# Loads ahead of the attention in another order, and the layer norm's inverse from 88 rows

## The chip, the cores and the metric

The kernel runs on the 8 cores of one Trainium2 chip, each with its own inputs and no exchange between them. A core has five engines that run side by side and meet only at semaphores: TensorE (PE) for products, VectorE (DVE), ScalarE (ACT), GpSimd (POOL), and SyncE (SP), whose queue here only issues DMA loads and stores. POOL issues DMAs too, in a queue of its own. The time of an execution is that of the slowest core, in microseconds of device time.

## What is computed

One layer over 2048 prompt tokens and 8 new tokens for each of 8 samples. Two mixers work on the same input projection, are gated, concatenated, projected, and normalised. The reference, cut:

```python
qa, ka, va, ga, qb, fb, ib, gb = _project(x, w_in)
for window, dil in ((128, 1), (512, 4), (2048, 16)):      # 8 heads x 64, T5 bias by distance
    o, l = _dilated_prompt_cfg(qa, ka, va, rel_bias, window, dil)
    ...
attn = _combine_by_denominator(outs, lses)                # the three merged by their denominators
o_b, S = _hgrn2(qb, fb, ib, S0, lb, ...)                  # gated linear recurrence, 4 heads, 128x128 states
...
z = (ALPHA * x + jnp.einsum('bte,ed->btd', mix, w_out)).astype(jnp.float32)
mu = jnp.mean(z, axis=-1, keepdims=True)
var = jnp.mean(jnp.square(z - mu), axis=-1, keepdims=True)
y = (z - mu) * lax.rsqrt(var + NORM_EPS) * ln_g + ln_b
```

The new tokens do the same against a cache of 2048 keys and values and a recurrent state. Outputs are y, the windows of keys and values, and the states.

## The kernel before, in words

A core owns 256 prompt tokens (every second one of a quarter) and the 8 tokens of one sample, so 264 columns (`OWN`), with channels on the partitions: z is 8 tiles (`KD`) of 128 channels x 264 tokens.

**Projections** (`group`, until about 420 us). `plan()` writes the order of all projection groups by hand; PE works them off, ACT evacuates, DVE and POOL split inputs into a rounded part and a rest. The last groups are those of the values (V) and then of the keys (K) of the last tokens. `NGR` is the number of groups: a wait for `group_done >= NGR` is a wait for the last product of the projections. POOL writes the values to DRAM (`vrow`) as they come.

**Attention** (lines 857, 1123 and 1492: the loop `for u in range(NP + 2)` on PE, ACT and DVE). There are 8 units u: pair g = u // 2 of heads (`NG` = 4 groups) and block B = u % 2 of 128 tokens; n = 2u + x numbers the heads. One step u runs `scores(u)`, `turn(2u-2)`, `values(u-2)`, `turn(2u-1)` on PE, so the units are in different stages at once. DVE's `lowest(n)` adds the bias to the scores and finds their minimum (`p_done`), ACT's `exponential(n)` follows, PE's `turn` transposes, DVE's `keep_turned_keys` (`pt_done`) and ACT's `keep_quarter_keys` copy from PSUM, PE's `values(u)` multiplies by the values, DVE's `finish` scales. `scores(u)` waits until both minima of the unit before are taken; `turn(n)` waits until the copies of the turn before are done. In between stand the attention over the cache (`cache_scores(0..2)` in steps 2 and 3, each after DVE's `cache_lowest` of the part before, which needs `sbias`; `cache_turn`, `cache_values`), and the rounding of the output weights: ACT's `round_out_weights(n)` in steps 3, 4, 6, 7, 8, then POOL's `rest_of_out_weights(n)`. DVE's `rest_of_outputs(b)` makes the rest part of HGRN2's gated output; `project_b`, in step 8, is its first reader.

The bias of a group lies in `strip`, three buffers of [128, 2, 768], loaded from DRAM by 12 DMAs a group (`load_bias(g)`, line 1720). POOL's `mask_bias(g)` adds the core's key mask and makes `bias0`, the bias of block 0. The values of a group are `vd` (dilation 1), `v16` (dilation 16), both loaded by `load_values(g)`, and `v4` (dilation 4, two DMAs by `load_quarter_values(g)`), in two buffers each. `load_cache` loads the cache: lower keys `klow` and lower values `vlow`, 2 MB each, then the upper parts, 1 MB together.

All these buffers share memory with the projections' inputs, laid out by hand (`overlay`). So a load waits until what lay there has been read: `v4` lies where projection inputs lie until the last group, and waits for `NGR`. z lies where bias strips lie; its load waits for 12 minima.

**SP's queue**, in order, from 375 us: the strips of groups 0, 1, 2 (36 DMAs); `klow`, `vlow` (after the last V group); a wait until all values are in DRAM; `vd`, `v16` of groups 0 and 1; the sample's state out; `v4` of group 0 (after `NGR`); the cache's upper part; `v4` of group 1; `w_out` 0; the strips of group 3; `w_out` 1; the values of group 2; and so on.

**Output and layer norm.** `project_b` and `project_a` give 8 tiles each; DVE's `keep_b` and `keep_a` add them to z. ACT squares each tile, DVE adds tiles and squares up (`add_tile`), and PE's `add_channels` multiplies the two sums by a [128, 128] matrix of 1/1024, which leaves mean and mean square of each token in every partition. Then, all on 128 x 264: ACT squares the mean, DVE subtracts, ACT takes the root, DVE the reciprocal, POOL makes one Newton step of four operations, DVE multiplies z tile pair by tile pair, and ACT scales each tile by gain and shift (line 1075). SP stores two tiles at a time.

Of the kernel before, what the change touches and what calls it, by code (L numbers as in the profile page):

```python
# [32 lines left out]
OWN = NT + NOWN  # L33
HA, DA = 8, 64
# [197 lines left out]
def build(nc, a, o):  # L232
# [15 lines left out]
    with ExitStack() as whole:  # L248
# [9 lines left out]
        def overlay(side, *sets):  # L258

            made, room = [], 0  # L260
            for buffers in sets:
# [21 lines left out]
        lng, lnb, warm = sb("lng", [P, KD]), sb("lnb", [P, KD]), sb("warm", [P, 1])  # L283
# [18 lines left out]
            qp, qz, kmask, prob, probT, v4, vd, v16, strip, bias0, S0, khnS), (_, z, sums, sq, inv, var, step), (_, expand_r) = overlay(  # L302
# [6 lines left out]
             ("v4", [P, 2, 2, NBLK, P], F32),  # L309
             ("vd", [P, 2, NDENSE // P, P], F32), ("v16", [P, 2, NCLS, P], F32),  # L310
             ("strip", [P, 3, 2, UW], F32), ("bias0", [P, 2, UW], F32), ("S0", [P, HB, DB], F32), ("khnS", [P, DB], F32)],
            [("till_bias", [P, 2 * KD * (XWIDE + OWN) + K4 + 2 * NDENSE + 2 * NCLS * P + 2 * UW], F32),
             ("z", [P, KD, OWN], F32), ("sums", [P, 2, OWN], F32), ("sq", [P, 2, OWN], F32), ("inv", [P, OWN], F32), ("var", [P, OWN], F32), ("step", [P, OWN], F32)],
# [10 lines left out]
            [("wout", [P, KD, 2, D], F32R)])  # L324
        fd, v = (fdv[:, n * HB * QUARTER:(n + 1) * HB * QUARTER] for n in range(2))
# [33 lines left out]
        sq_kept, sum_done, st_sum, st_step, rstd_done, zc_done, zn_done, yg_done = sems(  # L359
            "y", "sq_kept", "sum_done", "st_sum", "st_step", "rstd_done", "zc_done", "zn_done", "yg_done")  # L360
# [81 lines left out]
        MEAN, SQUARE = 7, 4  # L442
# [4 lines left out]
        with nc.Block() as block:  # L447
            @block.tensor
            def _(pe):
# [443 lines left out]
                add_channels()  # L893

            @block.scalar
            def _(act):
# [170 lines left out]
                def square_channels(j):  # L1067
                    act.wait_ge(z_kept, j + 1)
                    if j >= 2:
                        act.wait_ge(sum_done, 2 * max(j - 2, 1))  # L1070
                    nc.scalar.activation(sq[:, j % 2], z[:, j], ACT.Square).then_inc(sq_kept, 1)
# [86 lines left out]
                act.wait_ge(st_sum, 1)  # L1158
                nc.scalar.activation(inv[:], banks[:, MEAN, 0:OWN], ACT.Square).then_inc(st_step, 1)
                act.wait_ge(st_step, 2)  # L1160
                nc.scalar.activation(inv[:], var[:], ACT.Sqrt).then_inc(st_step, 1)
                for j in range(KD):
                    scale_channels(j)

            @block.vector
            def _(dve):
# [153 lines left out]
                def lowest(n):  # L1320
# [3 lines left out]
                    if n >= 4:  # L1324
# [3 lines left out]
                                                   strip[:, g % 3, x] if B else bias0[:, x], -SCALE, 3e38, ALU.add, ALU.min, low[:, n:n + 1]).then_inc(p_done, 1)  # L1328
# [90 lines left out]
                def add_tile(j):  # L1419
                    dve.wait_ge(z_kept, j + 1)  # L1420
                    dve.wait_ge(sq_kept, j + 1)
                    if j >= 2:
                        dve.wait_ge(sum_done, 2 * (j - 1))
# [452 lines left out]
```

## Time and profile before

| | us |
|---|---|
| median of 3 runs | 534.29 (531.81 to 536.29) |
| the profiled execution | 533.58 |
| its span, slowest core (core 0) | 531.7 |
| spans of the 8 cores | 526.7 to 531.7 |
| PE busy | 491.7 (92%) |
| DVE, ACT, POOL busy | 223.4, 172.7, 107.9 |

The profile is of one execution. Times count from the span's start. Most views are of core 0, the slowest; some of core 1 or 3, which is then said. In a timeline row, the first number is the start, the second the length, both in us; "x4" counts merged instructions; in brackets stand the idle time of the engine just before and what ended it.

### The profile page before, as it was taken

Reading aid. Unit: us, or ns where it says so; the run is one execution under the profiler, and the core shown is the slowest. Engines: PE = TensorE matmul, PEld = TensorE weight load, DVE = VectorE, ACT = ScalarE, POOL = GpSimd, SP = SyncE. Lnnn points to the kernel's source line nnn. Section 1 sums busy time; section 2 is a strip of 40 time slices with the busy share of each in tenths; the row PEclk is TensorE's granted clock in tenths of the full one; section 3 lists DMA queues with packets and bytes.
Section 4 is the critical chain, followed back from the end, with each engine's and each line's share of the span. In section 5 each row is a group of like instructions: output and inputs, shape, how many; then the busy total and the mean of one; then the engine's idle time right before and its main releaser. Section 6 shows DMA issues by size and latency. Waiting matters only on the chain.

```text
span 531.7 us, 9897 instructions; the slowest of 8 cores (526.7 to 531.7 us)
## 1 busy us (share of the span) xinstructions
PE 491.7 (92%) x4198; PEld 430.8 (81%) x4198; DVE 223.4 (42%) x424; ACT 172.7 (32%) x341; POOL 107.9 (20%) x133
## 2 busy tenths in 40 slices
PE   2997999999999999999999999999999849999980
PEld 2996899897898989989799788998789626778980
DVE  3675525234352351224468453210200263655555
ACT  4642323113131242324451022310521441646223
POOL 1035230000003111110001000000203581248601
PEclk9999999999999999999999999999999986999996
DMA  7882490212128765448461130200437995563502
GB/s 197 245 245 99 141 210 21 80 60 79 55 50 167 176 166 141 130 126 243 122 225 33 41 91 21 100 1 20 139 141 234 247 191 176 170 199 130 81 1 81
DMA packets 37951, 67.49 MB, mean 127 GB/s; under 512 B 6822, under 2 KB 21942, under 8 KB 37524
## 3 DMA queue, kind: packets, MB, share of 16 engines
q1 hardware_dynamic: 30836, 52.27, 33.8%
q0 software_dynamic: 5968, 14.44, 11.4%
q8 instruction: 33, 0.54, 0.5%
q10 hardware_dynamic: 1104, 0.15, 0.2%
q14 instruction: 10, 0.08, 0.1%
HBM read 61.82 MB, written 15.11 MB: 145 GB/s over the span
## 4 chain that ended last, share of the span: by engine, by line
PE 74%; SPq 10%; DVE 5%; DMA 4%; ACT 2%; issue 2%; POOL 2%; ACTq 1%; DVEq 0%; POOLq 0%
PE banks L467 27%; PE banks L478 25%; SPq L1730 5%; SPq L1736 3%; PE banks L777 2%; PE banks L794 2%; DMA v<-vrow 2%; PE banks L534 2%; PE banks L695 1%; PE banks L555 1%; PE banks L671 1%; PE banks L690 1%; SPq L1737 1%; DMA raw<-in_w_f 1%; POOL W L1560 1%
## 5 line engine op out<-in xcount | busy, mean ns | idle before, releaser
L467 PE MATMUL banks<-X,W 128*128 128x256 f32 (+2 forms) x1248 | 158.2, 287 | 9.9 <-DVE W L1174 9.9
L467 PEld LDWEIGHTS banks<-X,W 128*128 128x128 f32 x1248 | 154.6, 191 | 11.2 <-DVE W L1174 10.1
L478 PE MATMUL banks<-W,X 128*128 128x512 f32 (+1 forms) x648 | 156.2, 397 | 3.4 <-POOL W L1560 3.4
L478 PEld LDWEIGHTS banks<-W,X 128*128 128x128 f32 (+1 forms) x648 | 118.7, 186 | 33.3 <-POOL W L1560 4.7
L1174 DVE TENSOR_TENSOR X<-raw,X 128x512 fp32r<-128x512 f32 (+2 forms) x45 | 30.8, 704 | 113.5 <-ACT X L904 113.5
L467 PE MATMUL banks<-Xo,Wo 128*128 128x264 f32 x384 | 49.6, 285 | 0.0
L467 PEld LDWEIGHTS banks<-Xo,Wo 128*128 128x128 f32 x384 | 48.1, 188 | 1.7 <-issue 1.0
L1174 DVE TENSOR_TENSOR Wo<-raw,Wo 128x1024 fp32r<-128x1024 f32 x15 | 19.7, 1312 | 43.6 <-ACT Wo L904 43.6
L938 ACT ACTIVATE fdv<-banks 128x512 f32<-128x512 f32 x16 | 9.6, 598 | 74.9 <-PE banks L478 74.9
L904 ACT ACTIVATE X<-raw 128x512 fp32r<-128x512 f32 (+2 forms) x45 | 27.6, 637 | 11.5 <-DMA raw<-in_x_kv 11.2
L1601 POOL TENSOR_TENSOR wout<-raw,wout 128x1024 fp32r<-128x1024 f32 x8 | 19.3, 2488 | 31.6 <-ACT wout L1035 31.6
L974 ACT ACTIVATE vst<-banks 128x512 f32<-128x512 f32 (+1 forms) x11 | 6.6, 597 | 56.7 <-PE banks L478 56.7
L1581 POOL DMA_DIRECT2D vrow<-vst x11 | 6.1, 557 | 90.1 <-ACT vst L974 90.0
L925 ACT ACTIVATE fb<-banks 128x512 f32<-128x512 f32 x12 | 7.2, 596 | 47.1 <-PE banks L467 42.3
L1174 DVE TENSOR_TENSOR W<-raw,W 128x1024 fp32r<-128x1024 f32 x12 | 14.6, 1224 | 13.5 <-ACT W L904 13.5
L1214 DVE TENSOR_TENSOR_SCAN E<-fb 128x256 f32<-128x256 f32 x24 | 17.4, 766 | 0.4
L1635 POOL DMA_DIRECT2D bias_vec<-fdv x2 | 1.0, 522 | 81.1 <-DVE fdv L1194 81.1
L904 ACT ACTIVATE W<-raw 128x1024 fp32r<-128x1024 f32 x14 | 14.8, 1056 | 6.9 <-DMA raw<-in_w_f 3.9
L904 ACT ACTIVATE Wo<-raw 128x1024 fp32r<-128x1024 f32 x15 | 15.9, 1058 | 1.3 <-DMA raw<-in_w_o 1.3
L1018 ACT ACTIVATE prob<-prob,low 128x768 f32<-128x768 f32 x16 | 14.9, 933 | 3.7 <-DVE low L1327 3.7
L1555 POOL TENSOR_TENSOR own_gb<-own_gb,sgm 128x264 f32<-128x264 f32 x4 | 3.8, 944 | 58.3 <-ACT own_gb L934 58.3
L1025 ACT ACTIVATE probT<-banks 128x256 f32<-128x256 f32 x16 | 6.1, 382 | 28.9 <-PE banks L674 28.8
(247 smaller groups left out, 624.6 us busy)
## 6 DMA issues: line engine op xcount, KB each, us to landing
raw<-in_w_o SPq DMA_DIRECT2D x15, 512.0 KB, 5.4
raw<-in_x_win SPq DMA_DIRECT2D x21, 256.0 KB, 3.4
raw<-in_x_kv SPq DMA_DIRECT2D x16, 256.0 KB, 2.8
raw<-in_w_out SPq DMA_DIRECT2D x8, 512.0 KB, 6.5
out_vwin_s<-in_cache_v POOLq DMA_DIRECT2D x8, 510.0 KB, 12.1
vrow<-vst POOLq DMA_DIRECT2D x10, 256.0 KB, 2.5
raw<-in_w_f SPq DMA_DIRECT2D x4, 512.0 KB, 5.5
out_kwin_s<-in_cache_kT POOLq DMA_DIRECT2D x8, 256.0 KB, 4.8
```

The source lines that it names most:

```text
L467: mm = pe.matmul(out, w[wp][:, k], X[:, xp, k, c0:c0 + n], start=(k == 0 and m == 0), stop=(k == KD - 1 and m == 2))
L478: mm = pe.matmul(out, X[:, xp, k, c0:c0 + m], rows_of(wp, k), start=(k == 0 and n == 0), stop=(k == KD - 1 and n == 2))
L534: mm = pe.matmul(banks[:, 5, c], khn[:, t, c], v[:, 2 * (s % 2) + t, c], start=(t == 0), stop=(t == 1))
L777: mm = pe.matmul(out, wout[:, k, wp, j * P:(j + 1) * P], x[:, k - 4], start=(k == 4 and m == 0), stop=(k == KD - 1 and m == 2))
L794: mm = pe.matmul(out, wout[:, k, wp, j * P:(j + 1) * P], x[:, k], start=(k == 0 and m == 0), stop=(k == 3 and m == 2))
L904: nc.scalar.activation(hi, r, ACT.Copy).then_inc(hi_done, 1)
L1018: nc.scalar.activation(prob[:, n % 4], prob[:, n % 4], ACT.Exp, bias=low[:, n:n + 1], scale=-1.0, accum_out=den[:, n:n + 1]).then_inc(e_do ...
L1174: tt(lo, r, hi.bitcast(F32), ALU.subtract).then_inc(split_done, 1)
L1214: ins = nc.vector.tensor_tensor_scan(E[:, h, 1:], fb[:, h], fb[:, h], 1.0, ALU.mult, ALU.min)
L1601: ptt(wout[:, k, 1], raw[:, n % RAW], wout[:, k, 0].bitcast(F32), ALU.subtract).then_inc(wo_lo, 1)
L1730: sp.dma_start(strip[rows, u, x, c0:c0 + n], src).then_inc(strip_landed[u], 16)
L1736: sp.dma_start(vd[:, u], vrow[DENSE0:T, w].rearrange("(n p) d -> p n d", p=P)).then_inc(v_landed[u], 16)
```

## The change

Memory. The three strips become three buffers; that of group 2 takes the place of `v4`, which moves to where projection inputs are no longer read; z moves to the place of the strip of group 1 and of `bias0`, and its load waits for 14 minima.

SP's queue. After the strips of groups 0 and 1: `klow`; the values of group 0 with `v4` (no wait for `NGR`); `vlow`; the values of group 1 with `v4`; the sample's state; the cache's upper part (after `NGR`); the strips of group 2; then `w_out` 0 and on as before.

Layer norm. DVE first ends all sums, in an order that has the tiles' sum ready ahead of the squares'. PE spreads only the mean to all partitions. For the variance it multiplies the sums as stationary operand, 88 tokens at a time, by one column of `ones`, so that mean and mean square lie as 3 columns in 88 rows. DVE works out the variance there in three small instructions, POOL raises it to the power -0.5, and PE spreads the result to all partitions by three products (the column broadcast, times the identity). The root on ACT, the reciprocal, and the Newton step go. Centring runs while the inverse is made. ACT scales five tiles, DVE three.

Rests. `rest_of_outputs(0)`, `(1)` and `(NBLK)` move on DVE from steps 1 and 2 to step 4, behind `rest_of_attention(1)`.

```diff
-             ("v4", [P, 2, 2, NBLK, P], F32),
-             ("vd", [P, 2, NDENSE // P, P], F32), ("v16", [P, 2, NCLS, P], F32),
-             ("strip", [P, 3, 2, UW], F32), ("bias0", [P, 2, UW], F32), ...
+             ("strip2", [P, 2, UW], F32),
+             ("v4", [P, 2, 2, NBLK, P], F32), ("vd", ...), ("v16", ...),
+             ("strip0", [P, 2, UW], F32), ("strip1", [P, 2, UW], F32), ("bias0", [P, 2, UW], F32), ...
...
                 def add_channels():
-                    pe.wait_ge(sum_done, 2 * (KD - 2))
                     pe.wait_ge(ones_set, 1)
-                    for n, bank in enumerate((MEAN, SQUARE)):
-                        pe.matmul(banks[:, bank, 0:OWN], ones[:], sums[:, n], start=True, stop=False)
                     pe.wait_ge(z_kept, KD)
-                    pe.matmul(banks[:, MEAN, 0:OWN], ones[:], z[:, KD - 1], start=False, stop=True).then_inc(st_sum, 1)
-                    pe.wait_ge(sq_kept, KD)
-                    pe.matmul(banks[:, SQUARE, 0:OWN], ones[:], sq[:, (KD - 1) % 2], start=False, stop=True).then_inc(st_sum, 1)
+                    pe.wait_ge(sum_done, KD - 1)
+                    pe.matmul(banks[:, MEAN, 0:OWN], ones[:], sums[:, 0], start=True, stop=True).then_inc(mean_spread, 1)
+                    for n in range(2):
+                        if n == 1:
+                            pe.wait_ge(square_done, KD - 1)
+                        for t, cols in enumerate(token_blocks):
+                            mm = pe.matmul(banks[0:ROWS, STATS, 4 * n + t:4 * n + t + 1], sums[:, n, cols], ones[:, 0:1], start=True, stop=True)
+                    mm.then_inc(st_sum, 1)
+
+                def spread_inverse():
+                    pe.wait_ge(rstd_done, 1)
+                    for t, cols in enumerate(token_blocks):
+                        mm = pe.matmul(banks[:, INVERSE, cols], inv[:, 0, t:t + 1].to_broadcast([ROWS, P]), ident[0:ROWS, 0:ROWS],
+                                       start=True, stop=True)
+                    mm.then_inc(st_spread, 1)
...
-                nc.scalar.activation(warm[:], lbs[:, 1, 0:1], ACT.Sqrt)
                 for j in range(KD):
                     square_channels(j)
...
-                for j in range(KD):
+                for j in range(5):
                     scale_channels(j)
...
                     if u == 1:
-                        rest_of_outputs(0)
-                        rest_of_outputs(1)
                         gate_outputs(NBLK)
-                    if u == 2:
-                        rest_of_outputs(NBLK)
...
                     if u >= 3:
                         rest_of_attention(u - 3)
+                    if u == 4:
+                        rest_of_outputs(0)
+                        rest_of_outputs(1)
+                        rest_of_outputs(NBLK)
...
+                keep_a(KD - 1)
+                add_tile(KD - 2)
+                add_tile(KD - 1)
+                add_square(KD - 2)
+                add_square(KD - 1)
+                centre(0)
+                find_variance()
+                for n in range(1, KD // 2):
                     centre(n)
-                    if n == 0:
-                        invert_deviation()
                 for n in range(KD // 2):
                     normalise(n)
+                for j in range(5, KD):
+                    scale_channels(j)
...
-                ptt(step[:], inv[:], inv[:], ALU.mult).then_inc(rstd_done, 1)
...
+                pool.wait_ge(st_step, 3)
+                ptt(inv[:, 0], inv[:, 1], half[0:ROWS, 0:3], ALU.pow).then_inc(rstd_done, 1)
...
                     if g >= 2:
                         sp.wait_ge(pv_done, 2 * (g - 1))
-                    else:
-                        sp.wait_ge(group_done, NGR)
...
                 load_bias(0)
                 load_bias(1)
-                load_bias(2)
-                load_cache(True)
+                load_cache(0)
                 for u in range(2):
                     sp.wait_ge(vst_free[u], 16 * (7 - 2 * u))
                 load_values(0)
+                load_quarter_values(0)
+                load_cache(1)
                 load_values(1)
+                load_quarter_values(1)
                 sp.wait_ge(ss_done, 1)
                 sp.dma_start(o["hgrn_s"].rearrange("h k v -> k h v"), S0[:]).then_inc(stored, 16)
-                load_quarter_values(0)
-                load_cache(False)
-                load_quarter_values(1)
+                load_cache(2)
+                load_bias(2)
                 load_out_weights(0)
                 load_bias(3)
...
-                sp.wait_ge(p_done, 12)
+                sp.wait_ge(p_done, 14)
```

## Rows read from the trace of the kernel before

**Rows 1.** List of cores: span, mean granted clock of TensorE.

```profile
core 0: 531.7 us, clock 0.978
core 1: 529.1 us, clock 0.983
...
core 3: 527.7 us, clock 0.988
```

**Rows 2.** Timeline of PE on core 0 (start, length, line, operation).

```profile
420.30 0.92 PE L648 MATMUL banks<-kden,qp 64*128 64x384 f32 x4
...
439.44 1.55 PE L690 MATMUL banks<-probT,vd 128*64 128x128 f32 x12 [4.79 <-DMA v<-vrow]
...
447.24 0.97 PE L648 MATMUL banks<-kden,qp 64*128 64x384 f32 x4
...
474.71 0.88 PE L690 MATMUL banks<-probT,vd 128*64 128x128 f32 x12
```

**Rows 3.** Timeline of SP's DMA queue on core 0.

```profile
375.32 27.34 SPq L1730 DMA_DIRECT2D strip<-bias_rep  x36
...
409.27 13.47 SPq L1736 DMA_DIRECT2D vd<-vrow  x1
...
426.91 1.68 SPq L1747 DMA_DIRECT2D v<-vrow  x2
...
433.33 13.97 SPq L1730 DMA_DIRECT2D strip<-bias_rep  x12
```

**Rows 4.** Windows on core 0: busy us by engine, granted clock, DMA share, GB/s.

```profile
440.00:450.00 10.00, 10.00 (x126) 6.51 (x122) 2.57 (x6) 0.38 (x1) 0.41 (x1) 0.63 0.58 170
```

**Rows 5.** Timeline of PE on core 3.

```profile
423.28 0.92 PE L648 MATMUL banks<-kden,qp 64*128 64x384 f32 x4
...
435.95 0.63 PE L671 MATMUL banks<-ident,prob 128*128 128x128 f32 x4 [1.59 <-issue]
...
442.22 0.92 PE L648 MATMUL banks<-kden,qp 64*128 64x384 f32 x4
...
446.90 1.06 PE L720 MATMUL banks<-klow,qb_s 128*32 128x512 f32 x8 [1.77 <-DVE smn L1376]
```

**Rows 6.** Timeline of DVE on core 3.

```profile
446.14 0.69 DVE L1376 CUSTOM_DVE_ANT_1 sprob<-banks,sbias 128x512 f32<-128x512 f32 x1 [5.46 <-DMA sbias<-bias_rep_s]
```

**Rows 7.** Timelines of DVE and ACT on core 0, the end.

```profile
515.08 0.43 DVE L1417 TENSOR_TENSOR z<-banks,z 128x264 f32<-128x264 f32 x1 [0.35 <-PE banks L794]
...
524.02 2.56 DVE L1444 TENSOR_TENSOR z<-z,inv 128x528 f32<-128x528 f32 x4 [1.09 <-POOL inv L1713]
...
524.76 4.09 ACT L1075 ACTIVATE z<-z,lnb,lng 128x264 f32<-128x264 f32 x8 [5.49 <-DVE z L1444]
```

**Rows 8.** Source view of line 1747 (the loads of `v4`), core 0.

```profile
DMA to landing us min/median/max: 4.0/6.1/11.5
```

**Rows 9.** Timeline of DVE on core 0, step 1.

```profile
429.13 3.36 DVE L1406 TENSOR_TENSOR mlo_b<-own_gb,mhi_b 128x512 fp32r<-128x512 f32 x2
```

**Rows 10.** Waits of PE on core 1, 395 to 450: us, times, longest.

```profile
PE banks L720 <- DVE smn L1376: 1.3, 1, 1.3
PE banks L671 <- issue: 0.9, 1, 0.9
```

**Rows 11.** Source view of line 1767 (the loads of `w_out`), core 0.

```profile
DMA to landing us min/median/max: 3.5/6.5/12.1
```

**Rows 12.** Timeline of ACT on core 0, step 4.

```profile
463.00 1.04 ACT L1035 ACTIVATE wout<-raw 128x1024 fp32r<-128x1024 f32 x1
```

**Rows 13.** Timeline of POOL on core 0: its powers by -0.5.

```profile
382.07 1.69 POOL L1609 TENSOR_TENSOR rs<-rs,half 128x8 f32<-128x8 f32 x1
...
423.32 0.58 POOL L1609 TENSOR_TENSOR rs<-rs,half 128x1 f32<-128x1 f32 x1
```

**Rows 14.** Timeline of PE on core 1.

```profile
427.81 1.65 PE L648 MATMUL banks<-kden,qp 64*128 64x384 f32 x4 [3.51 <-DVE low L1327]
```

More of the change, by code:

```diff
@@ L301, in build @@
         (X0, X1, Xo, Wo, fdv), (_, vst, kd3, qd, at, khn3), (
-            qp, qz, kmask, prob, probT, v4, vd, v16, strip, bias0, S0, khnS), (_, z, sums, sq, inv, var, step), (_, expand_r) = overlay(
+            qp, qz, kmask, prob, probT, strip2, v4, vd, v16, strip0, strip1, bias0, S0, khnS), (_, z, sums, sq, stats, inv), (_, expand_r) = overlay(
             "left",
@@ L308, in build @@
             [("qp", [P, NG, NBLK, P], F32), ("qz", [P, NG, NBLK, 4, 48], F32), ("kmask", [P, UW], F32), ("prob", [P, 4, UW], F32), ("probT", [P, 3, UW], F32),
-             ("v4", [P, 2, 2, NBLK, P], F32),
-             ("vd", [P, 2, NDENSE // P, P], F32), ("v16", [P, 2, NCLS, P], F32),
-             ("strip", [P, 3, 2, UW], F32), ("bias0", [P, 2, UW], F32), ("S0", [P, HB, DB], F32), ("khnS", [P, DB], F32)],
-            [("till_bias", [P, 2 * KD * (XWIDE + OWN) + K4 + 2 * NDENSE + 2 * NCLS * P + 2 * UW], F32),
-             ("z", [P, KD, OWN], F32), ("sums", [P, 2, OWN], F32), ("sq", [P, 2, OWN], F32), ("inv", [P, OWN], F32), ("var", [P, OWN], F32), ("step", [P, OWN], F32)],
+             ("strip2", [P, 2, UW], F32),
+             ("v4", [P, 2, 2, NBLK, P], F32), ("vd", [P, 2, NDENSE // P, P], F32), ("v16", [P, 2, NCLS, P], F32),
+             ("strip0", [P, 2, UW], F32), ("strip1", [P, 2, UW], F32), ("bias0", [P, 2, UW], F32), ("S0", [P, HB, DB], F32), ("khnS", [P, DB], F32)],
+            [("till_strip", [P, NG * NBLK * (P + 4 * 48) + 12 * UW + 4 * NBLK * P + 2 * NDENSE + 2 * NCLS * P], F32),
+             ("z", [P, KD, OWN], F32), ("sums", [P, 2, OWN], F32), ("sq", [P, 2, OWN], F32), ("stats", [ROWS, 2, 3], F32), ("inv", [ROWS, 2, 3], F32)],
             [("till_fdv", [P, 2 * KD * (XWIDE + 2 * OWN) + 2 * KD * P], F32), ("expand_r", [P, HALF], F32R)])
@@ L324, in build @@
             [("wout", [P, KD, 2, D], F32R)])
+        strips = (strip0, strip1, strip2)
         fd, v = (fdv[:, n * HB * QUARTER:(n + 1) * HB * QUARTER] for n in range(2))
@@ L441, in build @@
         za_banks = (6, 7, 4, 5, 1, 2, 3, 6)
-        MEAN, SQUARE = 7, 4
+        MEAN, STATS, INVERSE = 7, 4, 5
+        token_blocks = [slice(n * ROWS, (n + 1) * ROWS) for n in range(3)]
         def block_cols(b):
@@ L1327, in lowest @@
                     nc.vector.tensor_tensor_reduce(prob[:, n % 4], banks[:, 2 + 2 * x:4 + 2 * x].rearrange("p a n -> p (a n)")[:, 0:UW],
-                                                   strip[:, g % 3, x] if B else bias0[:, x], -SCALE, 3e38, ALU.add, ALU.min, low[:, n:n + 1]).then_inc(p_done, 1)
+                                                   (strips[g % 3] if B else bias0)[:, x], -SCALE, 3e38, ALU.add, ALU.min, low[:, n:n + 1]).then_inc(p_done, 1)
                 def keep_turned_keys(n):
@@ L1532, in _ @@
                 keep_a(0)
-                for j in range(1, KD):
+                for j in range(1, KD - 1):
                     keep_a(j)
@@ L1536, in _ @@
                         add_tile(j - 1)
-                spread_variance()
-                for n in range(KD // 2):
+                        add_square(j - 1)
+                keep_a(KD - 1)
[6 more added lines that the diff above has]
+                for n in range(1, KD // 2):
                     centre(n)
-                    if n == 0:
-                        invert_deviation()
                 for n in range(KD // 2):
                     normalise(n)
+                for j in range(5, KD):
+                    scale_channels(j)
             @block.gpsimd
@@ L1585, in mask_bias @@
                 def mask_bias(g):
-                    two = strip[:, g % 3]
+                    two = strips[g % 3]
                     wide = lambda c0, n: kmask[:, c0:c0 + n].unsqueeze(1).to_broadcast([P, 2, n])
@@ L1729, in load_bias @@
                                 src = bass.AP(tensor=rep.tensor, offset=(2 * g + x) * LT + base, ap=[[L - qc, 4], [L - qm, 16], [1, n]])
-                                sp.dma_start(strip[rows, u, x, c0:c0 + n], src).then_inc(strip_landed[u], 16)
+                                sp.dma_start(strips[u][rows, x, c0:c0 + n], src).then_inc(strip_landed[u], 16)
                 def load_values(g):
```

63 lines of the change are left out of this document (33 added, 30 removed).

## The prediction

> **What bounds the kernel now.** I read the list of cores first: the slowest core sets the time, core 0 with 531.7 us, while cores 1 and 3 end at 529.1 and 527.7 [rows 1]. So a gain on core 0 alone is worth 2.6 us at most, and each term below is asked of several cores. TensorE (PE) is busy 92% of the span, so the places to look at are its idle stretches, in the waits and the timeline.
>
> The first lies at the head of the attention: on core 0 PE stands 4.79 us for `v<-vrow`, the dilation 4 values [rows 2]. The timeline of SP's queue shows why [rows 3]: 36 strip loads take 27.34 us, then the cache and the first values go out, the second `vd` is held 13.47 us behind what is queued, and only at 426.91 do the dilation 4 values leave. After the idle time PE is granted 0.63 of its clock from 440 to 450 [rows 4], a mean of its two levels of 1.2 and 2.4 GHz. From the first scores (420.30) to those of the fourth step (447.24) core 0 needs 26.94 us [rows 2], core 3 only 18.94 (423.28 to 442.22) [rows 5]. Core 3 has no wait for these values; its step 3 waits for another load: VectorE (DVE) stood 5.46 us for `sbias`, the cache's bias, which POOL loads [rows 6].
>
> The second place is the end. DVE adds PE's last product to the last tile at 515.08, and 16.62 us pass to the end of the span: sums, root and reciprocal, four POOL steps, four products by the inverse, eight scalings in a row on ScalarE (ACT), the store [rows 7].
>
> **The change part by part.** *Values first.* Group 2's strips leave the head of the queue: 12 x 0.76 = 9.1 us less ahead of the cache [rows 3]. The value loads then go out no later than they did: `vd` and `v16` had left by 409.27, and with 1.68 for the dilation 4 pair that follows now, all have left by 411. With the slowest landing seen of that line, 11.5 [rows 8], they are in by 422.5. PE asks for them at 434.65 (439.44 less the 4.79), or 432.6 with the next part's gain. The wait goes, with some 10 us to spare; if that cover were gone, it would return one for one.
>
> *Two rests moved.* In step 1 `rest_of_outputs` holds DVE for 3.36 us [rows 9] ahead of `keep_turned_keys(1)`, and PE's turn of step 2 waits: 1.59 on core 3 [rows 5], 0.9 on core 1 [rows 10]. This wait goes. In step 4 the three instructions stand behind `rest_of_attention(1)` and before `lowest(10)`; behind that minimum wait the exponential and PE's scores of step 6. Ends: nothing (PE has the values of step 3 in hand meanwhile) and 3.4 (all of it on the path). I take 0.7, near the lower end, because of that work of PE.
>
> *What core 0 then does.* Its head becomes core 3's without the rests: 18.94 - 1.59 = 17.35 us in place of 26.94, so 9.6 less.
>
> *Next to be late: the cache's bias.* `cache_lowest(0)` in step 2 needs `sbias`; behind it on DVE stand the minima of step 3, and behind those PE's second scores over the cache. On core 3 it came 22.9 us after the first scores (446.14) and cost PE 1.77 [rows 5, 6], on core 1 it cost 1.3 [rows 10]. POOL issues it as before. Ends: it lands as before (nothing won), or in time, which gives back the 1.77 and the 1.3. I take it in time: 768 KB of strips and the held-up values no longer travel with it. The Trainium skill ("DMA: Bandwidth & Descriptors", section "Queues, rings and completion order") says that each DMA engine takes turns between queues, packet by packet. By that rule POOL's load moves at its turns whenever SP's queue holds anything, whatever SP's order, and the sum would be the first rival's.
>
> *Loads moved behind.* Group 2's strips, `w_out` 0, group 3's strips, `w_out` 1 and the values of group 2 now follow the last projection's wait, at 420.0. The cache's upper half takes about 3.0 (6.4 between 426.91 and 433.33, less two value pairs). 24 strips at 0.76 to 1.16 (13.97 / 12, under load) put `w_out` 1 at 441.3 to 451.0; with 3.5 to 12.1 for its landing [rows 11] it is in at 444.8 to 463.1. ACT rounds it at 463.00 [rows 12], now 453.4: cost 0 to 9.7. With the cache's 4 MB sent before, I take the fast issue, and 0. The values of group 2 need up to 5.9 us of SP (19.3 from 409.27 to the end of the pair at 428.59, less the hold of 13.47): out by 447 to 457, in by 453 to 469, wanted at 474.71 - 9.6 = 465.1 [rows 2]: 0 to 3.7, taken 0. z's load waits for the minima of step 6 rather than 5; from there to its first use in step 8 lie about one and a half steps of 6.9 us (447.24 to 474.71 are four), 10.3, against a landing of up to 12: 0 to 1.7, taken 0. The table load for the root goes from ACT; it lay beside PE's last projections: 0.
>
> *The end.* Counted from 515.08 [rows 7]. Keeping the tile and four adds of 264 columns, 0.43 each: +2.1. The mean's product runs beside them. The first centring takes 0.64 (2.56 / 4), and the three products of the squares run under it: +2.8. Copy and two small steps over 88 rows, each between 0 and 0.43, taken 0.2: +3.4. The power on POOL over three columns lies between 0.58 (one column) and 1.69 (eight) [rows 13]; by columns 0.9: +4.3. Three spreading products are not in the trace: below them lies 0, above them the 0.92 of a group of four score products, 1.65 on core 1 at the lower clock [rows 5, 14]. Taken 0.5: +4.8. The other three centrings, from +3.3, end at +5.2 and hide that path by 0.4; power and products at their upper ends would cost 1.5. Normalising 4 x 0.64: +7.8. Three scalings on DVE at 0.43: +9.1, while ACT's five (4.09 / 8 = 0.51 each, from +5.9) end at +8.5. From the last scaling to the end 2.85 as before (528.85 to 531.7): +11.95. Before 16.62: the end gains 4.7 (3.2 to 5.5).
>
> **The sum.** By cores, head, end and moved rests:
> core 0: 531.7 - 9.6 - 4.7 + 0.7 = 518.1; core 3: 527.7 - 1.6 - 1.8 - 4.7 + 0.7 = 520.3; core 1: 529.1 - 0.9 - 1.3 - 4.7 + 0.7 = 522.9. Core 1 is last because its second scores waited 3.51 us for DVE's first minima and then ran at the lower clock (1.65 in place of 0.92, 0.7 on that group alone) [rows 14]; without such a delay it would be some 2 us earlier. I take 522.0, between. The profiled execution took 533.58, 1.88 outside the span: 523.9. That is 1.8% below it, and 1.9% below the median of the runs, 534.29, which lies 0.7 above it.
>
> **The rivals.** (1) `sbias` takes the values' place. If it lands as long after the first scores as on core 3, the moved rests win nothing at the head either. Core 1 gets 529.1 - 4.7 + 0.7 = 525.1; core 0 420.30 + 22.9 + (531.7 - 447.24) - 4.7 + 0.7 = 523.7, with 3 us of delay as core 1 had, some 525. So 525.1 + 1.9 = 527. For it: the 5.46 us. Against: less is queued then.
> (2) The moved strips make `w_out` 1 or group 2's values late by 1 to 7 us: 525 to 531, middle 527. For it: 1.16 us a strip under load. Against: that load held the cache's 4 MB.
> (3) The change doesn't do what it says: the values are late as before, since the cache's lower keys (2 MB) stand ahead of them still. Only the end is won: 533.58 - 4.7 = 528.9. Against: the 10 us to spare.
> (4) Slower. The values of group 2 leave SP last. If they are held as the second `vd` was, 19.3 us in all [rows 3], from 451.5 they have left at 470.8 and land 11.5 later, 482.3, 17.2 after PE asks: 523.9 + 17.2 = 541.1. It decides from a landing at 475.5, 10.4 after 465.1. Against: no 2 MB load stands ahead of them.
>
> **How the numbers follow.** Forecast 0.52 (519.5 to 526), first rival 0.22, second 0.12, third 0.06, slower 0.04, below 519 0.04. The range 519.0 to 529.0 leaves out the slower case, the fastest, and a part of (2) and (3), some 0.14. A measurement of this kernel tells about 1% from no change; 1% below the median is 528.9. Faster: 0.52 + 0.04 + 0.22, three quarters of (2) and a little of (3), 0.88; same 0.08; slower 0.04.
>
> **What would show it.** No wait of PE for `v<-vrow`; 17 to 18 us from first to fourth scores on core 0; no wait of the cache's minimum for `sbias` over 1 us; `w_out` 1 rounded without a wait for its load; some 12 us from the last kept tile to the end, the power about 0.9. It is wrong if a wait for a load of several microseconds stands again in PE's or DVE's rows between 425 and 470, or if the end takes over 13.5.

## The result, and the profile after

The changed kernel took 528.3 us (median of 4 runs, 526.1 to 531.7), the kernel before, run beside it, 534.1: ratio 0.9899, 95% interval 0.9864 to 0.9933. A later set of 6 runs (`changed_again`) gave 527.8 and 0.9912 [0.9879, 0.9946]. So the change makes the kernel about 1% faster. That is 4.4 us above the forecast of 523.9 and also above the band of 519.5 to 526 that stood for the forecast itself; the stated range of 519 to 529 holds it because it had room for the rivals. A few executions in which one die's cores ran longer at a lower granted clock are left out of every number here and below.

| us | before | after | forecast |
|---|---|---|---|
| median of the runs | 534.1 | 528.3 | 523.9 |
| span of the slowest core, profiled execution | 531.7 | 527.1 | 522.0 |
| first to fourth scores, core 0 | 26.94 | 20.74 (17.65 in the second profile) | 17.35 |
| first to fourth scores, mean of the cores | 23.6 | 19.6 (17.9) | |
| sixth to seventh scores, mean of the cores | 7.7 | 9.8 (9.9) | 7.7 + 0.7 |
| last kept tile to the end, mean of the cores | 16.5 | 13.25 (13.44) | 11.95 |

List of cores after (the rows that answer to [rows 1]); the slowest is now core 2:

```profile
core 0: 526.4 us, clock 0.980
core 1: 522.3 us, clock 0.984
core 2: 527.1 us, clock 0.987
core 3: 525.9 us, clock 0.984
core 4: 524.7 us, clock 0.986
```

Timeline of PE on core 0 after, the scores of the first four and of the sixth and seventh step, and the wait between the last two; it answers to [rows 2] (dots mark rows left out):

```profile
421.77 0.92 PE L651 MATMUL banks<-kden,qp 64*128 64x384 f32 x4
...
427.27 1.65 PE L651 MATMUL banks<-kden,qp 64*128 64x384 f32 x4 [3.39 <-DVE low L1335]
...
434.49 1.65 PE L651 MATMUL banks<-kden,qp 64*128 64x384 f32 x4
...
442.51 0.92 PE L651 MATMUL banks<-kden,qp 64*128 64x384 f32 x4
...
456.28 0.92 PE L651 MATMUL banks<-kden,qp 64*128 64x384 f32 x4
...
464.58 1.12 PE L736 MATMUL banks<-ident,sprob 128*128 128x128 f32 x4 [2.53 <-ACT sprobT L1059]
...
467.47 0.92 PE L651 MATMUL banks<-kden,qp 64*128 64x384 f32 x4
```

The wait for `v<-vrow` is gone, on core 0 and on every other core. Two other waits have grown on this core: the one before the second scores is 3.39 us where it was 2.09, and in step 5, where no such wait stood, PE waits 2.53 us for the turned probabilities of the cache that ACT copies. The seventh scores follow the sixth by 11.19 us; before it was 8.13 there (461.06 to 469.19).

**The wait in step 5.** DVE, POOL and ACT on core 0 around it, their timelines one after another:

```profile
458.56 3.55 DVE L1414 TENSOR_TENSOR mlo_b<-own_gb,mhi_b 128x512 fp32r<-128x512 f32 x3
462.03 0.94 DVE L1335 CUSTOM_DVE_ANT_0 prob<-banks,strip 128x768 f32<-128x768 f32 x1
...
459.35 2.71 POOL L1625 TENSOR_TENSOR wout<-raw,wout 128x1024 fp32r<-128x1024 f32 x1 [5.70 <-ACT wout L1048]
...
458.22 1.06 ACT L1048 ACTIVATE wout<-raw 128x1024 fp32r<-128x1024 f32 x1
...
463.02 0.94 ACT L1031 ACTIVATE prob<-prob,low 128x768 f32<-128x768 f32 x1 [3.41 <-DVE low L1335]
```

The three moved rests take 3.55 us, while POOL takes the rest of `w_out` 1 beside them. Behind the rests stand the minimum of step 5 (462.03), behind that ACT's exponential, behind that the copies for which PE waits. On core 2, where POOL came later, the same three took 1.39. By the source view of line 1414 two of the instructions on core 0 take 0.69, as they do alone; the third and last, the smallest (32 columns), took 2.35 and ended when POOL did, at 462.1. POOL's operation, 2.38 where it ran alone, started in the second of the three and took 2.71. The Trainium skill ("SBUF — State Buffer", section "SBUF: two separate sides") calls the port that VectorE and GpSimd share an exclusive lock: an operation of VectorE with two inputs from the memory and one of GpSimd that reads the memory block each other for a whole instruction. These rows agree: the third rest ended with POOL's operation. So the engines of this kernel don't meet at semaphores alone.

**The wait before the second scores.** PE on core 4, then POOL's first masked bias there, then the landing of the key mask (last column):

```profile
430.39 1.65 PE L651 MATMUL banks<-kden,qp 64*128 64x384 f32 x4 [6.58 <-DVE low L1335]
...
425.09 1.80 POOL L1615 TENSOR_TENSOR bias<-strip,kmask 128x768 f32<-128x768 f32 x1 [10.56 <-DMA kmask<-in_kmask]
...
kmask<-in_kmask POOLq DMA_DIRECT2D x1, 384.0 KB, 16.5
```

PE waits for a minimum, DVE for the biased strip, POOL for the mask. It landed 9.6 to 16.5 us after its issue in this profile. PE's wait is 2.1 on the cores where it took up to 11.9, and more where it took 12.9 to 16.5; so some 12 us is what this path bore in this profile.

**The end**, core 2: timelines of DVE, then of POOL, then of PE, and below two windows (us, busy us by engine, granted clock, DMA share, GB/s). They answer to [rows 7].

```profile
513.58 0.43 DVE L1425 TENSOR_TENSOR z<-banks,z 128x264 f32<-128x264 f32 x1 [0.35 <-PE banks L797]
...
516.76 0.16 DVE L1441 COPY stats<-banks 88x6 f32<-88x6 f32 x1 [0.30 <-PE banks L810]
...
517.23 1.92 DVE L1451 TENSOR_TENSOR z<-z,banks 128x528 f32<-128x528 f32 x3
519.94 2.55 DVE L1457 TENSOR_TENSOR z<-z,banks 128x528 f32<-128x528 f32 x4 [0.79 <-PE banks L816]
522.41 1.07 DVE L1461 TENSOR_SCALAR z<-z,lng,lnb 128x264 f32<-128x264 f32 x3
...
517.38 0.89 POOL L1731 TENSOR_TENSOR inv<-inv,half 88x3 f32<-88x3 f32 x1 [18.93 <-DVE inv L1445]
...
515.04 0.68 PE L805 MATMUL banks<-sums,ones 128*128 128x264 f32 x2 [1.49 <-DVE sums L1431]
...
518.33 1.58 PE L816 MATMUL banks<-ident,inv 88*128 88x88 f32 x6 [1.60 <-POOL inv L1731]
...
517.00:519.00 2.00, 0.68 (x3) 0.68 (x4) 1.97 (x5) 0.00 (x0) 0.89 (x1) 0.50 0.00 0
519.00:521.00 2.00, 0.91 (x5) 0.68 (x4) 1.21 (x3) 0.32 (x1) 0.00 (x0) 0.50 0.00 0
```

The order is the forecast's, and the power takes 0.89. The three products of the spread (six records in the trace) take 1.58 at a granted clock of 0.50, the lower level of 1.2 GHz, after PE had stood 1.49 and 1.60 us; the centring ends at 519.15, and normalising starts 0.79 later. The clock doesn't fall on every core: on cores 4 and 5 here, and on 5 and 6 of the second profile, the spread takes 0.90 behind the same two waits, at a granted clock of 0.96 to 1.00 over its first microsecond, and the end 12.7 to 13.0. Core 5 of the second profile:

```profile
513.37 0.90 PE L816 MATMUL banks<-ident,inv 88*128 88x88 f32 x6 [1.60 <-POOL inv L1731]
```

What decides between the two is not settled here.

### The profile page after: what moved, and what is told of

It is laid out like the page before. It is cut to its first block, busy times and chain, and to the rows that moved or that the text cites. A ratio compares the mean times of both kernels' runs of the same rounds, so it can differ in the third digit from the quotient of the medians.

```text
span 527.1 us, 9924 instructions; the slowest of 8 cores (520.7 to 527.1 us)
## 1 busy us (share of the span) xinstructions
PE 491.1 (93%) x4210; PEld 430.2 (82%) x4210; DVE 221.6 (42%) x430; ACT 168.6 (32%) x334; POOL 105.4 (20%) x130
## 4 chain that ended last, share of the span: by engine, by line
PE 66%; SPq 9%; DMA 8%; issue 6%; DVE 4%; POOL 4%; ACT 2%; ACTq 1%; DVEq 0%; POOLq 0%
PE banks L481 29%; PE banks L470 25%; SPq L1748 4%; SPq L1763 2%; DMA raw<-in_x_kv 2%; PE banks L537 2%; DMA raw<-in_w_out 2%; DMA vrow<-vst 2%; DMA raw<-in_w_f 1%; PE banks L558 1%; POOL wout L1625 1%; POOL W L1584 1%; PE banks L526 1%; DMA more<-in_x_own 1%; SPq L1755 1%
## 5 line engine op out<-in xcount | busy, mean ns | idle before, releaser
L470 PEld LDWEIGHTS banks<-X,W 128*128 128x128 f32 x1248 | 154.7, 191 | 12.1 <-DVE W L1182 11.1
L1182 DVE TENSOR_TENSOR W<-raw,W 128x1024 fp32r<-128x1024 f32 x12 | 14.7, 1226 | 13.0 <-ACT W L917 12.8
L1222 DVE TENSOR_TENSOR_SCAN E<-fb 128x256 f32<-128x256 f32 x24 | 15.3, 679 | 0.4
```

Of the source, the lines that this page charges most:

```text
L470: mm = pe.matmul(out, w[wp][:, k], X[:, xp, k, c0:c0 + n], start=(k == 0 and m == 0), stop=(k == KD - 1 and m == 2))
L1182: tt(lo, r, hi.bitcast(F32), ALU.subtract).then_inc(split_done, 1)
L1222: ins = nc.vector.tensor_tensor_scan(E[:, h, 1:], fb[:, h], fb[:, h], 1.0, ALU.mult, ALU.min)
```

## The experiments

Time is set by the slowest core, and that one changes from run to run. To weigh single parts I therefore also use the span as a mean over the 8 cores and all runs of a kernel, less the same of the kernel before, run on the same chip. From the spread of the runs such a difference has a standard error of 0.3 to 0.5 us, and the distance between two rows of the table one of 0.4 to 0.7.

| kernel | median us | ratio to before, 95% | mean span less before |
|---|---|---|---|
| ln_only | 531.0 | 0.9926 [0.9895, 0.9958] | 526.4 - 529.5 = -3.1 |
| rests_u6 | 530.3 | 0.9926 [0.9898, 0.9954] | -5.6 |
| mask_first | 530.9 | 0.9930 [0.9901, 0.9959] | -5.9 |
| mask_on_sp | 528.0 | 0.9890 [0.9848, 0.9932] | -7.1 |
| rests_back | 527.2 | 0.9867 [0.9829, 0.9905] | 521.5 - 529.0 = -7.5 |
| no_meet | 527.5 | 0.9865 [0.9824, 0.9906] | -7.6 |
| all_three | 525.9 | 0.9836 [0.9795, 0.9878] | -9.0 |
| changed_again | 527.8 | 0.9912 [0.9879, 0.9946] | 522.4 - 528.3 = -5.9 |
| w1_no_meet | 525.7 | 0.9873 [0.9841, 0.9905] | -7.5 |
| all_four | 523.1 | 0.9813 [0.9789, 0.9838] | 518.8 - 528.3 = -9.5 |

**ln_only: the layer norm alone.** The kernel before with the new `add_channels`, `spread_inverse`, `find_variance`, the power and the split scalings, nothing else.

> The kernel before with the new layer norm alone (88 rows of 3 tokens, its products, two engines for the scalings); loads and rests as before. Theory (the tail gives 3.2 us by itself and nothing else of the change touches it): last kept tile to end 13.2 us in the mean of the cores instead of 16.5, everything ahead of it as before, so about 531 us, ratio 0.994. Rival (the tail is shorter only because the other edits leave PE and the memory in another state): more than 15 us there, ratio 0.997 or above.

Last kept tile to end 13.65 in the mean, mean span -3.1, 531.0 us. The theory holds, with an end 0.45 longer than it said: the end is worth about 3 us by itself, and the rest of the change about as much again.

**rests_u6: the rests later.**

```diff
-                    if u == 4:
+                    if u == 6:
                         rest_of_outputs(0)
```

> The changed kernel with the three rests of the outputs issued in step 6 instead of step 4. Theory (in step 4 they meet GpSimd's rest of w_out on the same memory port, 3.55 us instead of 1.4, and the exponential behind them is late): scores(5) to scores(6) 8.1 to 9 us on all cores instead of about 11 on five of them, no wait of PE for the turned cache probabilities over 1 us; the last kept tile 2 us earlier in the mean, the time 526 to 527.5 since the slowest core of the profiled run was one that did not have the stall. Rival (the long step 5 is the lower granted clock and not the rests): scores(5) to scores(6) stays at 10 to 11, time 528.

Step 5 became short on seven cores (7.6 to 8.1; 10.5 on core 0), as the theory said. The time didn't follow (530.3; 526 to 527.5 was expected): the rests met POOL again. From the last scores to the last kept tile it is 39.2 us in the mean here and 37.0 in the changed kernel, so what step 5 won was lost behind it. Core 1, DVE and POOL in step 6, then PE behind them:

```profile
470.44 3.57 DVE L1414 TENSOR_TENSOR mlo_b<-own_gb,mhi_b 128x512 fp32r<-128x512 f32 x3
...
471.23 5.06 POOL L1625 TENSOR_TENSOR wout<-raw,wout 128x1024 fp32r<-128x1024 f32 x2 [7.35 <-ACT wout L1048]
...
476.03 0.63 PE L674 MATMUL banks<-ident,prob 128*128 128x128 f32 x4 [1.08 <-issue]
478.29 0.63 PE L674 MATMUL banks<-ident,prob 128*128 128x128 f32 x4 [1.41 <-DVE probT L1342]
```

So it isn't the step that matters, but whether POOL is at work.

**rests_back: the rests where they were.**

```diff
+                        rest_of_outputs(0)
+                        rest_of_outputs(1)
                         gate_outputs(NBLK)
...
+                    if u == 2:
+                        rest_of_outputs(NBLK)
...
-                    if u == 4:
-                        rest_of_outputs(0)
```

> The changed kernel with the three rests of the outputs back in steps 1 and 2, where the kernel before has them. Theory (moved, they cost more than they save): scores(5) to scores(6) 7.6 to 8.1 us on all cores, the wait before the turns of step 1 back (about 1.6 us, on scores(2) to scores(3)); span in the mean of the cores 522 to 523, against 523.7 of the changed kernel. Rival (the move pays, as predicted): 524 to 525.5, because the wait of step 1 comes back on all cores and the long step 5 stays.

The wait of step 1 came back in part (1.1 to 1.9 on four cores), step 5 takes 8.2 in the mean, and the mean span is 1.6 better than that of the changed kernel (-7.5 against -5.9, `changed_again`). Not all of that is the move's. In the two profiles, step 5 is 1.7 shorter here; from first to fourth scores the kernel takes 0.9 more, although a stretch at line 723 in which PE stands, and which no edit touches (see the end of the next section), is 0.7 shorter here. So by the profiles the move wins about 1.6 ahead of the fourth scores and loses about 1.9 in steps 5 and 6. As far as these runs show it doesn't pay, and it loses between 0.3 and 1.6. Against ln_only, this kernel has only the new loads in addition: they are worth 4.4 us (7.5 - 3.1), and the profiles have the same 4.4 between the first and the fourth scores (23.2 to 18.8).

**no_meet: the same rests, without POOL beside them.**

```diff
                 rest_of_out_weights(0)
+                pool.wait_ge(blo_done, NBLK + 1)
                 rest_of_out_weights(1)
```

> The changed kernel with GpSimd's rest of w_out 1 held until the three rests of the outputs are done on VectorE. Theory (the two engines slow each other where they meet): the three rests take 1.4 us in all on every core instead of 3.55, PE's wait for the turned cache probabilities is at most 0.5, scores(5) to scores(6) 7.6 to 8.1 on all cores; span in the mean of the cores 521.5 to 522.5. Rival (the rests are slow or late by themselves, by the work queued ahead of them on VectorE): 3 us or more, scores(5) to scores(6) 10 to 11 on most cores, mean span 523.7.

The three take 1.39 on every core, and six of eight have a step 5 of 8.1 to 8.3. Cores 1 and 2 still stall, 11.7 and 11.0. DVE on core 0; then, on core 1, ACT and PE:

```profile
453.42 1.39 DVE L1414 TENSOR_TENSOR mlo_b<-own_gb,mhi_b 128x512 fp32r<-128x512 f32 x3
...
460.20 1.06 ACT L1048 ACTIVATE wout<-raw 128x1024 fp32r<-128x1024 f32 x1 [3.83 <-DMA raw<-in_w_out]
...
462.99 0.71 PE L736 MATMUL banks<-ident,sprob 128*128 128x128 f32 x4 [3.62 <-ACT sprobT L1059]
```

A second cause: `w_out` 1 is late, and ACT's exponentials stand behind its rounding. Both theories of this run had named one cause only. The mean span is 1.7 better than the changed kernel's, but step 5 gives only 0.9 of it (8.9 in place of 9.9); in the profiles 1.2 more lies in the stretch at line 723, which the edit doesn't touch.

**changed_again: the changed kernel once more.**

> The changed kernel as it is, beside the two that follow, because the key mask's landing differed between runs with the same loads (9.6 to 16.5 us in its first profile, 8.8 to 12.1 in no_meet). Theory (the mask's landing is near the point from which it counts, some 12 us, and varies by run): landing 9 to 13 us, scores(0) to scores(3) 16.5 to 18 us here instead of 19.6, the stall of step 5 as before on most cores (scores(5) to scores(6) 10 to 11), mean span 522.5 to 523.5. Rival (the changed kernel's mask is always late): scores(0) to scores(3) 19 to 20, mean span 523.7.

The mask landed after 8.7 to 12.4 us and cost at most 0.5; the head takes 17.9 in the mean, the mean span is 522.4. So the late mask belongs to some runs and is no standing cost of the change: in the profile of the kernel before it took 11.1 to 13.4. Step 5 is long in the mean as before (9.9), but not for one reason. On cores 1, 3 and 5 the rests collide (3.56), and step 5 takes 10.6 to 11.3; on cores 0, 2, 4, 6 and 7 ACT waits 1.4 to 3.2 for `w_out` 1, POOL comes later for it, and the rests take 1.39. Where SP sent `w_out` 1 by 443.5 to 444.2 (cores 1, 3, 5) it is the first, where it sent it at 447.9 to 452.1 the second: a core without the one delay gets the other, though on core 7, with the shortest of ACT's waits, step 5 stays at 8.1. SP's queue on core 0, then ACT:

```profile
426.23 12.02 SPq L1748 DMA_DIRECT2D strip<-bias_rep  x12
...
439.05 10.16 SPq L1748 DMA_DIRECT2D strip<-bias_rep  x12
449.26 0.46 SPq L1785 DMA_DIRECT2D raw<-in_w_out  x1
...
457.35 1.06 ACT L1048 ACTIVATE wout<-raw 128x1024 fp32r<-128x1024 f32 x1 [2.69 <-DMA raw<-in_w_out]
```

**mask_first and mask_on_sp: the key mask earlier.** The first holds SP's queue until the mask is there, the second sends the mask from SP's queue.

```diff
+                sp.wait_ge(mask_landed, 16)
                 load_cache(1)
```

> The changed kernel with the low half of the cached values (2 MB) and all that stands behind it on SP's queue held until the key mask has landed. Theory (the key mask is late because the loads issued by need fill the DMA engines): the key mask lands 8 to 10 us after its issue instead of 13 to 15, PE's wait for the first minimum falls from 3 to 6.6 us to about 2.1, scores(0) to scores(3) 17.5 to 18.5 us in the mean of the cores instead of 19.6, time 526 to 527. Rival (GpSimd's queue is slow in itself: a store of values stands ahead of the mask in it): landing still 12 us or more, scores(0) to scores(3) 19.5, time 528 or, with the later values, above it.

```diff
-                pool.dma_start(kmask[:], a["kmask"].to_broadcast([P, UW])).then_inc(mask_landed, 16)
...
+                sp.wait_ge(group_done, group_of[("K", NSB - 2, 1)] + 1)
+                sp.dma_start(kmask[:], a["kmask"].to_broadcast([P, UW])).then_inc(mask_landed, 16)
                 load_cache(1)
```

> The changed kernel with the key mask's load issued from SP's queue ahead of the low half of the cached values, not from GpSimd's. Theory (contention, whatever the queue): in the hardware queue it comes behind the 2 MB of keys and the first values and lands 9 to 12 us after its issue, PE's wait for the first minimum 2 to 3.5 us, scores(0) to scores(3) about 18.5, time 527. Rival (GpSimd's queue is what is slow): it lands within 8 us, PE's wait 2.1 on all cores, scores(0) to scores(3) about 17.5, time 526.

Landing of the mask on core 4 in mask_first, in mask_on_sp and in changed_again:

```profile
kmask<-in_kmask POOLq DMA_DIRECT2D x1, 384.0 KB, 4.8
```

```profile
kmask<-in_kmask SPq DMA_DIRECT2D x1, 384.0 KB, 5.5
```

```profile
kmask<-in_kmask POOLq DMA_DIRECT2D x1, 384.0 KB, 10.8
```

From POOL's own queue it lands in 4.6 to 8.0 us when SP's is held: what slows it is what travels beside it, not its queue, and the rival of mask_first falls. That is the rule of the Trainium skill on which the forecast's first rival drew ("DMA: Bandwidth & Descriptors", section "Queues, rings and completion order": the DMA engines take turns between queues), and these runs agree with it as far as they go. PE's wait is the 2.1 on all cores in both. From SP's queue the mask lands in 5.5 to 9.5 us, under the 9 to 12 that the theory of mask_on_sp gave: the keys ahead of it had landed on every core before it was sent. Six of the eight landings meet the number of that run's rival, but its reason, a slow queue of GpSimd's, is the one that mask_first takes away. Yet mask_first won no time: the hold also moves `w_out` 1, whose load leaves SP 4 to 7 us later than in changed_again on five cores (2.7 in the mean of all), on all eight cores ACT waited 2.6 to 3.4 for `w_out` 1 (with the rests at 1.39, so without any collision), and step 5 took 10.7. This shows that cause by itself. mask_on_sp is 1.2 better in the mean, but not by the mask, which cost `changed_again` at most 0.5 on one core: in its profile the stretch at line 723 is 1.2 shorter.

**all_three: mask on SP's queue, no meeting, and PE kept busy at the end.** In addition to the two diffs:

```diff
+                def keep_busy(n):
+                    for _ in range(n):
+                        pe.matmul(banks[:, 0, 0:OWN], wout[:, 0, 0, 0:P], mhi_a[:, 0], start=True, stop=True)
                 def add_channels():
+                    keep_busy(10)
                     pe.wait_ge(ones_set, 1)
...
                 def spread_inverse():
+                    keep_busy(10)
                     pe.wait_ge(rstd_done, 1)
```

> The changed kernel with the key mask on SP's queue, GpSimd's rest of w_out 1 held as in no_meet, and ten products into a bank that nobody reads behind the last projection and ten more behind the sums of the squares (they add nothing to the result). Theory: scores(0) to scores(3) 16.5 us in the mean, scores(5) to scores(6) 7.6 to 8.1, and the granted clock stays at 1.0 up to the spread of the inverse, whose six products take 0.8 us instead of 1.6, so the tail is 12.4 us; mean span 519.5, time 523 to 525. Rival for the products (the spread is slow by its loads and not by the clock, or the added products only queue ahead of it): 1.5 us or more, tail 13.2 or longer, mean span 520.5.

The end: PE's spread on core 4 and the windows around it.

```profile
514.73 0.90 PE L822 MATMUL banks<-ident,inv 88*128 88x88 f32 x6 [0.28 <-POOL inv L1737]
...
512.00:514.00 2.00, 2.00 (x22) 1.93 (x21) 1.77 (x6) 0.00 (x0) 0.21 (x1) 1.00 0.00 0
514.00:516.00 2.00, 1.35 (x10) 0.98 (x8) 1.89 (x4) 0.00 (x0) 0.68 (x1) 1.00 0.00 0
```

The clock stays at 1.00, the upper level of 2.4 GHz, the spread takes 0.90, the tail 12.64 on every core within 0.05. So the products make sure on all cores of what happens on some without them (mask_first, which has none, comes to 12.8 in the mean). The head is 16.4, of which 1.15 less than in `changed_again` lies at line 723. The forecast of step 5 missed: 9.7 in the mean, since all cores come earlier now and ACT waits 1.9 to 3.7 for `w_out` 1 on all of them. The time, 525.9, is just above the 523 to 525 expected.

**w1_no_meet and all_four: `w_out` 1 ahead of the last strips**, on top of no_meet and of all_three.

```diff
                 load_out_weights(0)
+                load_out_weights(1)
                 load_bias(3)
-                load_out_weights(1)
```

> no_meet with the load of w_out 1 issued ahead of the twelve strips of the last pair of dilations, so some 10 us earlier. Theory (in no_meet two cores and in all_three all of them still stall in step 5 because ScalarE's rounding of w_out 1 waits 1 to 3.8 us for its load, ahead of the exponentials): no wait of ScalarE for that load, scores(5) to scores(6) 8.1 on all cores, mean span 520 to 521 against 521.4. Rival (the last strips or the next weights then come late in its place, or the rounding is not what the exponentials stand behind): GpSimd waits for the strips and VectorE for the last bias by 1 us or more, scores(6) to scores(7) 10 or more, mean span 521.5 or above.

> all_three with the load of w_out 1 ahead of the twelve strips of the last pair of dilations. Theory: scores(0) to scores(3) 16.4, scores(5) to scores(6) 8.1, tail 12.6 us, last kept tile 2 us earlier than in all_three; mean span 518 to 518.5, time 522 to 524. Rival (late strips take the place of the late weights, since PE is earlier here than in the other kernels): scores(6) to scores(7) 10 or more, mean span 520.

ACT's rounding on core 4 in all_four, with no wait before it; then PE's copy behind it:

```profile
450.67 1.05 ACT L1054 ACTIVATE wout<-raw 128x1024 fp32r<-128x1024 f32 x1
...
454.87 0.71 PE L736 MATMUL banks<-ident,sprob 128*128 128x128 f32 x4 [0.36 <-ACT sprobT L1065]
```

No core of all_four waits for that load. Step 5 takes 8.1 to 8.2 on seven cores in either kernel (8.9 on the eighth, where ACT had waited 1.8 and 2.1 us for `w_out` 0), and the strips, sent one issue later, cost nothing: scores(6) to scores(7) are 8.8 to 8.9 apart. w1_no_meet has the mean span that no_meet has, within the uncertainty, so the shorter step 5 isn't shown to be worth time there. all_four has the lowest time of this study, 523.1 us, 1.9% below the kernel before and 1% below the changed one; its interval overlaps that of all_three. Its head was 17.6 in the profile, not the 16.4 that I expected.

## Why the forecast was too low, step by step

**Values first: right.** No core waits for `v<-vrow`. By rests_back less ln_only the new loads are worth 4.4 us in the mean of the cores. On core 0 the head came to 17.65 in the second profile, against 17.35; the first had 3.4 more, by the late mask and the low clock that follows a wait (0.50 from 430 to 435). That the second comes so close is luck in part: the 17.35 was taken over from core 3, whose first scores over the cache hold 1.3 us in which PE stands (line 720, 2.33 for 1.06), and core 0 has 0.9 of the same kind (line 723, 1.93). With neither such a stretch nor a low clock the head takes 16.0, as on four cores of all_three.

**The moved rests, 0.7: the step that failed.** Step 5 became 2.2 us longer in the mean (7.7 to 9.9), by the collision and by the late `w_out` 1, and the move doesn't pay (rests_back). The 0.7 comes near what the rests cost where they met nothing and `w_out` 1 was in time: 0.5 to 0.6 (step 5 at 8.1 against 7.6 in ln_only). Where only the collision stands, cores 1, 3 and 5 of the second profile, it is 3.0 to 3.7 (10.6 to 11.3 against 7.6), so the upper bound of 3.4 was nearer, and not high enough. What I left out was that the rests have a partner. The hint stood in [rows 9]: 3.36 us for two instructions, the same that take 0.69 each where POOL is idle, with POOL masking a bias beside them (its operations on `bias` run from 429.06 to 433.34 on that core). I took 3.36 for their duration and never asked why.

**`w_out` 1, 0 to 9.7, taken 0: failed too.** ACT waits 1.4 to 3.2 for it on five cores of the second profile; PE loses 1.7 to 2.2 where ACT's wait is 2.7 to 3.2. The bound held this; the choice of the lower end did not. I had taken the fast issue, 24 strips from 423.0 to 441.3. On core 0 of the second profile they left from 426.2 on and took 23.0 us with `w_out` 0 among them, so `w_out` 1 left at 449.3, landed 8.1 later, and came 2.7 after ACT was ready. Over the cores it leaves SP at 447.7 in the mean, as before the change (447.6), while its use has moved forward. My second rival had this mechanism, at the weights and not at the values of group 2, which came in time.

**The cache's bias: taken in time, late on four cores.** DVE still waits 1.2 to 3.3 us for `sbias` on four cores of the first profile and 1.6 to 2.8 on three of the second, which I had said it would not by more than 1. The price was smaller than the term: PE loses 1.4 by it on one core of the first profile and 0.9 on one of the second.

**The end, 4.7: mis-sized; it gave 3.2 and 3.0.** On core 2 normalising starts 6.4 us after the last kept tile and not 5.2: the spread took 1.58 and not 0.5, by the clock, near the upper bound of 1.65 that I had for the lower clock and set aside. From the last scaling to the end it is 3.6 us and not 2.85. The power, 0.9, was right. At the upper clock the spread would still have been 0.9.

**The slowest core: mis-sized.** I summed three cores and took 522.0, 1.6 above their mean of 520.4. Over the runs the slowest of the eight lies 3.0 (first set) and 3.7 us (second) above the mean of all, much as it did before (2.7 to 4.2 in the three sets). The mean itself came to 522.4 to 523.7. So of the 4.4 us some 2 to 3.3 are terms that were too good, and some 1.4 to 2.1 the distance from the mean to the slowest.

Of the signs that I had named, the end of the wait for `v<-vrow`, the head of core 0 (second profile) and the power of 0.9 came; `sbias` without a wait over 1 us and `w_out` 1 without a wait did not; the end, 13.25 and 13.4 in the mean, stayed just under the 13.5 that would have made the forecast wrong, and DVE's 3.3 us for `sbias` on one core is close to the other such sign, a wait of several microseconds for a load.

By number alone the rival nearest to 528.3 is the third, 528.9, and it falls by its mechanism, since the wait for the values is gone; so does the fourth, as no core waits for the values of group 2. Rivals 1 and 2 both said 527. The second had one of the causes that stood, the late `w_out` 1. The first had the wrong load: of POOL's transfers it was the mask that cost PE most in one profile. None had the collision.

Open: in the third step PE stands up to 1.9 us in the middle of its first scores over the cache (line 723; 720 before), waiting for nothing that the trace shows. Core 6 of `changed_again`:

```profile
437.27 1.05 PE L723 MATMUL banks<-klow,qb_s 128*32 128x512 f32 x2
439.92 1.06 PE L723 MATMUL banks<-klow,qb_s 128*32 128x512 f32 x6 [1.61 <-issue]
```

These eight records take 1.06 us on every core of mask_on_sp, no_meet and w1_no_meet and 1.1 in the mean of all_three, but 2.3 to 2.5 in the mean of `changed_again`, rests_u6 and mask_first, 1.6 in rests_back, 1.4 in all_four and ln_only (one core alone in each, 3.96 and 3.48), 1.8 in the changed kernel's first profile, and 1.9 in the kernel before. None of the edits touches these instructions, and I have not tried to settle it. As it differs by more than 1 us between kernels, the differences of 1 to 2 us in the table of the experiments can't be put down to an edit until the profiles show where they lie.

## What to carry to other kernels

When an instruction of VectorE is moved, look first at what one of it costs alone and what GpSimd does at both places: a mean duration that is twice another row's can be a collision, and then it depends on what the partner does at the new place. When a wait goes, every later load is wanted that much earlier, so those behind it in the queue need the same check as the one that was moved. And sum a program of several cores for its mean, then add the distance to the slowest that the runs of before show.

## What the runs showed of the hardware that I had not expected

Three rests of VectorE take 1.39 us alone and 3.55 beside one operation of GpSimd of 2.4 us, which itself becomes 2.71. A load of 384 KB on GpSimd's queue lands in 4.6 to 8.0 us with SP's queue held (mask_first) and in 8.7 to 16.5 with it full (the changed kernel's two profiles). Three small products (six records) take 1.58 us at a granted clock of 0.50 after waits of 1.5 and 1.6 us on most cores, but 0.90 on two of the eight in each profile of the changed kernel, where the clock had not fallen. With twenty products that nobody reads put into those waits they take 0.90 at 1.00 on all eight cores, which brings the last scaling 0.7 us nearer to the last kept tile (9.76 to 9.08 us behind it) where the clock fell before; the whole end takes 12.64, against 13.25 and 13.44 in the mean of the changed kernel.
